# Two routed-expert layers: order of index reads, gathers and low parts, splits by halves, and one memory unit moved

## The diff under test

SyncE reads one index before the first transfers and the other three before the third expert's. ScalarE and VectorE split each unit in two halves of columns. The group counts get a semaphore of their own, and five of eight gather steps stand ahead of the first expert, three behind its first product. VectorE's low part of a gathered expert's hidden block goes ahead of the next split; the groups' results are split by halves. Dummy products are put into the routers, ahead of the last scatter and of the first output projection. The memory's value unit and memory head 3 move behind the sums of squares of layer 0, whose output projection reads from XTH and XTL.

```diff
             def moe(layer):                     # SyncE
-                first = [sp.value_load(GI[0:1, p:p + 1], min_val=0, max_val=EXPERTS - 4) for p in range(4)]
+                first = []
+                def read_order(ps):
+                    for p in ps:
+                        first.append(sp.value_load(GI[0:1, p:p + 1], min_val=0, max_val=EXPERTS - 4))
...
+                read_order(range(1))
                 for c in range(EXPERTS + 1):
+                    if c == 2:
+                        read_order(range(1, 4))
...
             def mem_beside(layer, PN, PT):      # TensorE
                     if r == 0:
+                        if layer == 0:
+                            mem_scores(0, QM0, (3,))
                         mem_turn(PN, (0, 1))
...
+            def stay_awake(products):
+                for _ in range(products):
+                    pe.matmul(PB[:, 0, :], CTH[:, 0, 0:P], CTH[:, 0:2, :], start=True, stop=True)
...
             def scatter(p):
-                pe.wait_ge(s["yg_lo"], n.next("yg"))
+                n.next("yg", 2)
                 for t in range(NT):
                     for h in range(2):
+                        if t == 0:
+                            pe.wait_ge(s["yg_lo"], n.at("yg") - 1 + h)
...
                 for k in range(KC):             # router logits
+                    if k in (2, 4, 6):
+                        stay_awake(1)
...
                 mm.then_inc(s["rt_full"], 1)
+                claim(0, counted=False)
+                stay_awake(4)
                 pe.wait_ge(s["oh_ready"], layer + 1)
                 for t in range(NT):
-                    pe.matmul(Y[:, 0, 64:68], ONES[:, :], OH[:, t, :], start=t == 0, stop=t == 1)
+                    mm = pe.matmul(Y[:, 1, 512:516], ONES[:, :], OH[:, t, :], start=t == 0, stop=t == 1)
+                mm.then_inc(s["cnt_full"], 1)
...
+                stay_awake(10)
                 pe.wait_ge(s["sel_ready"], layer + 1)
-                for k in range(KC):
+                gather(range(5))
...
                         cols_T(0, new=c == 0)
                         if c == 0:
+                            gather(range(5, KC))
+                            slot_gates()
                             read(1)
                         cols_T(1)
...
+                claim(0, counted=False)
+                stay_awake(10)
                 scatter(3)
...
-            side = [..., ("Tm", 1), ("Nm", 2)]
+            side = [..., ("Tm", 1), ("Nm", 3)]
...
-            out_rows(first=3, between=mem_beside(0, PN0, PT0))
+            side_unit(8)
+            pe.wait_ge(s["ss_read"], 3)
+            for _ in range(6):
+                pe.matmul(Y[:, 1, 512:1024], CTH[:, 0, 0:P], CTH[:, 0:2, :], start=True, stop=True)
+            out_rows(first=3, between=mem_beside(0, PN0, PT0), ah=XTH, al=XTL)
...
             def split(k=1, i=0):                # ScalarE
-                    act.activation(HI[:, slot, 0:w], RAW[:, slot, 0:w], ACT.Copy).then_inc(s["w_hi"], 1)
+                    for half in (slice(0, w // 2), slice(w // 2, w)):
+                        act.activation(HI[:, slot, half], RAW[:, slot, half], ACT.Copy).then_inc(s["w_hi"], 1)
...
-                split()
-                gather_scaled(range(2, KC))
+                gather_scaled((2, 3, 4))
                 table(SILU_SET)
                 split(2)
+                gather_scaled((5, 6, 7))
+                split()
...
             def split(k=1, i=0):                # VectorE
-                    dve.wait_ge(s["w_hi"], n.u + 1 + i * RING)
-                    dve.tensor_tensor(LO[:, slot, 0:w], RAW[:, slot, 0:w], HI[:, slot, 0:w].bitcast(F32),
-                                      ALU.subtract).then_inc(s["w_split"], 1)
+                    for half in range(2):
+                        dve.wait_ge(s["w_hi"], 2 * n.u + 1 + half + i * (2 * RING))
+                        c = slice(half * (w // 2), half * (w // 2) + w // 2)
+                        ins = dve.tensor_tensor(LO[:, slot, c], RAW[:, slot, c], HI[:, slot, c].bitcast(F32), ALU.subtract)
+                        if half:
+                            ins.then_inc(s["w_split"], 1)
...
                 for c in range(EXPERTS):        # VectorE, experts
-                    if c > 4:
-                        hidden(c - 1)
                     used()
...
                         if c % 4 == 0 and c > 4:
                             group_low(c // 4 - 1)
+                        if 4 <= c < EXPERTS - 1:
+                            hidden(c)
                         if c < EXPERTS - 1:
                             split()
```

More of the change, by code:

```diff
@@ L126, in build_kernel @@
         z_full sp_act sp_ready la_full ea_done am_ready so_full log_a
-        rt_full r_dve r_act gt_ready gt_sb oh_ready gi_ready sel_ready xg_full xg_f xg_hi xg_lo gw_full gw_sb ht_full st_ready yg_full yg_hi yg_lo y_last
+        rt_full r_dve r_act gt_ready gt_sb oh_ready gi_ready sel_ready xg_full xg_f xg_hi xg_lo gw_full gw_sb cnt_full ht_full st_ready yg_full yg_hi yg_lo y_last
         h_mul h_gb h_hi h_lo
@@ L385, in rows, with out_rows @@
                 mm.then_inc(s["w_used"], 1)
-            def out_rows(first=4, between=None):
+            def out_rows(first=4, between=None, ah=CTH, al=CTL):
                 yclaim(0)
@@ L394, in out_rows @@
                         pe.wait_ge(s["ct_lo"], n.next("ct"))
-                    rows(CTH, CTL, 2 * r, r == 0, r == 3)
+                    rows(ah, al, 2 * r, r == 0, r == 3)
                     if between is not None:
@@ L590, in moe, with gather @@
                     claim(b, counted=False)
+                stay_awake(10)
                 pe.wait_ge(s["sel_ready"], layer + 1)
                 x0 = KC * layer
-                for k in range(KC):
[L594 to L599, removed]
+                def gather(ks):
+                    for k in ks:
+                        if k >= 2:
+                            pe.wait_ge(s["xg_f"], x0 + k - 1)
+                        for t in range(NT):
+                            mm = pe.matmul(PB[:, 2 + k % 2, 0:SLOTS], XN[:, t, k * P:(k + 1) * P], SEL[:, t, :],
+                                           start=t == 0, stop=t == 1)
+                        mm.then_inc(s["xg_full"], 1)
+                gather(range(5))
                 pe.wait_ge(s["gt_ready"], layer + 1)
@@ L603, in moe, with slot_gates @@
                 mm.then_inc(s["rt_full"], 1)
[L604 to L609, removed]
+                def slot_gates():
+                    pe.wait_ge(s["xg_f"], x0 + KC - 1)
+                    for p in range(1, 4):
+                        for t in range(NT):
+                            mm = pe.matmul(PB[0:CAPS[p], 2, 4 * p:4 * p + 4], SEL[:, t, OFFS[p]:OFFS[p] + CAPS[p]],
+                                           F1[:, t, :], start=t == 0, stop=t == 1)
+                    mm.then_inc(s["gw_full"], 1)
                 for c in range(EXPERTS + 1):
@@ L686, in blk @@
                 return v[:, b * P:(b + 1) * P]
-            side = [("N", 2), ("N", 3), ("N", 0), ("T", 1), ("T", 2), ("T", 3), ("T", 0), ("Tm", 1), ("Nm", 2)]
+            side = [("N", 2), ("N", 3), ("N", 0), ("T", 1), ("T", 2), ("T", 3), ("T", 0), ("Tm", 1), ("Nm", 3)]
             def side_unit(j):
@@ L701, in _ @@
             for m, B in enumerate(LEVELS + [2 * P], 2):
-                side_unit(m - 1)
+                if m < 9:
+                    side_unit(m - 1)
                 pe.wait_ge(s["m_high"], m - 1)
@@ L710, in _ @@
                     level(m, [(j * P, blk(M, 2 * j), blk(M, 2 * j + 1)) for j in range(6)])
-            mem_scores(0, QM0)
+            mem_scores(0, QM0, (0, 1))
             yclaim(0, True)
@@ L722, in _ @@
                     mm.then_inc(s["o_full"], 1)
+            mem_scores(0, QM0, (2,))
             for j in range(3):
@@ L1023, in mem_transposed, with mixed @@
                     act.activation(PT[h], PB[:, h, :], ACT.Copy).then_inc(p_free[h], 1)
-            def mixed(c, src):
-                act.activation(CTH[:, c:c + 2, :], src, ACT.Copy).then_inc(s["ct_hi"], 1)
+            def mixed(c, src, hi=CTH):
+                act.activation(hi[:, c:c + 2, :], src, ACT.Copy).then_inc(s["ct_hi"], 1)
             def ffn(chunks, peel, gated):
@@ L1110, in group_high @@
                 def group_high(p):
-                    act.activation(YG[0][0:CAPS[p], :], PB[0:CAPS[p], 2:4, :].rearrange("p a b -> p (a b)"), ACT.Copy)\
-                        .then_inc(s["yg_hi"], 1)
+                    for h in range(2):
+                        act.activation(YG[0][0:CAPS[p], h * 512:(h + 1) * 512], PB[0:CAPS[p], 2 + h, :], ACT.Copy)\
+                            .then_inc(s["yg_hi"], 1)
                 act.wait_ge(s["r_dve"], n.next("rd"))
@@ L1185, in side_unit @@
                 used()
-                b = (2, 3, 0, 1, 2, 3, 0, 1, 2)[j]
+                b = (2, 3, 0, 1, 2, 3, 0, 1, 3)[j]
                 if j < 3:
@@ L1198, in _, with level_exp @@
```

(71 more changed lines are left out.)

## The computation

```python
mixed = concatenate([seq_out, memory_attention(qm, mem_k, mem_v)])   # 768 + 256 columns
x = post_norm(x, mixed @ w_o[layer], ...)
probs_g = softmax(x @ w_group + b_group); g_idx = top-1 group (of 4)
in_group = (x @ w_router + b_router) of that group                   # 4 experts
w_top, e_local = top-2 of softmax(in_group), renormed; gate = p_group * w_top
h = silu(x @ w_gate[e]) * (x @ w_up[e])                              # 16 experts, 1024 -> 256
y = sum over e of (h * gate[e]) @ w_down[e]                          # 256 -> 1024
x = post_norm(x, y, ...)
```

## Where the time went without the edit

| | before |
|---|---|
| median of 3 runs | 1849.78 us (1849.26 to 1850.37) |
| profiled execution | 1853.43 us, span 1851.7 us |
| mean granted TensorE clock | 0.968 |
| TensorE matmul busy | 1709.7 us (92%) |
| VectorE busy | 1043.3 us (56%) |
| ScalarE busy | 859.6 us (46%) |
| read from HBM | 314.84 MB, 171 GB/s over the span |

### One profiled run, no edit

One profiled execution on the slowest core, in us unless ns is written; L12 is line 12 of the kernel. 1 busy time (PEld: TensorE's weight loads), 2 busy tenths in 40 slices (PEclk: granted clock), 3 DMA queues, 4 the chain that ended last, 5 costly groups with the idle time before them and its releaser, 6 DMA issues.

```text
span 1851.7 us, 28032 instructions
## 1 busy us (share of the span) xinstructions
PE 1709.7 (92%) x11718; PEld 1570.3 (85%) x11718; DVE 1043.3 (56%) x1062; ACT 859.6 (46%) x919; POOL 95.8 (5%) x127
## 2 busy tenths in 40 slices
PE   6998898888988897879999999999999999989998
PEld 6996698776977797768999887899989998979997
DVE  4764557666555567666445564554454446654544
ACT  4545444555553445544443574533454434443333
POOL 8000003000200021000000000000000000000000
PEclk9998899999989999999999999999999999999999
DMA  7530267885510658874555442455545554536552
GB/s 233 176 109 35 92 209 226 276 272 167 180 46 1 223 189 287 272 245 145 185 191 188 137 153 70 159 182 181 182 159 183 189 194 158 181 117 206 181 182 91
DMA packets 236745, 317.19 MB, mean 171 GB/s; under 512 B 5561, under 2 KB 210704, under 8 KB 236656
## 3 DMA queue, kind: packets, MB, share of 16 engines
q1 hardware_dynamic: 234080, 309.09, 50.9%
q0 software_dynamic: 2576, 6.83, 1.4%
HBM read 314.84 MB, written 1.06 MB: 171 GB/s over the span
## 4 chain that ended last, share of the span: by engine, by line
PE 81%; DVE 9%; ACT 6%; issue 2%; DMA 1%; SPq 0%; ACTq 0%; DVEq 0%
PE PB L344 17%; PE PB L346 16%; PE PB L345 16%; PE Y L344 7%; PE Y L345 7%; PE Y L346 6%; DVE LO L1437 4%; ACT HI L941 4%; PE PB L521 2%; PE PB L523 1%; PE PB L522 1%; PE Y L682 1%; DMA RAW<-in_w_gate 1%; PE PB L410 1%; DVE ST L1502 1%
## 5 line engine op out<-in xcount | busy, mean ns | idle before, releaser
L1437 DVE TENSOR_TENSOR LO<-RAW,HI 128x2048 fp32r<-128x2048 f32 (+1 forms) x297 | 684.8, 2309 | 489.5 <-ACT HI L941 488.9
L941 ACT ACTIVATE HI<-RAW 128x2048 fp32r<-128x2048 f32 (+1 forms) x297 | 557.1, 1880 | 329.4 <-PE PB L346 199.0
L344 PE MATMUL PB<-XTH,HI 128*128 128x256 f32 x2128 | 606.6, 285 | 11.1 <-DVE XTL L1475 6.7
L345 PE MATMUL PB<-XTL,HI 128*128 128x256 f32 x2128 | 603.6, 284 | 0.0
L346 PE MATMUL PB<-XTH,LO 128*128 128x256 f32 x2128 | 603.5, 284 | 0.0
L344 PEld LDWEIGHTS PB<-XTH,HI 128*128 128x128 f32 x2128 | 409.8, 193 | 16.8 <-DVE XTL L1475 7.9
L345 PEld LDWEIGHTS PB<-XTL,HI 128*128 128x128 f32 x2128 | 409.9, 193 | 1.6
L346 PEld LDWEIGHTS PB<-XTH,LO 128*128 128x128 f32 x2128 | 409.8, 193 | 0.0
L344 PE MATMUL Y<-HI,HH 128*128 128x512 f32 x384 | 150.5, 392 | 2.7 <-DVE HL L1446 2.6
L345 PE MATMUL Y<-LO,HH 128*128 128x512 f32 x384 | 149.9, 390 | 0.0
L346 PE MATMUL Y<-HI,HL 128*128 128x512 f32 x384 | 149.5, 389 | 0.0
(11 more groups left out here) (398 smaller groups left out, 2276.0 us busy)
## 6 DMA issues: line engine op xcount, KB each, us to landing
RAW<-in_w_gate SPq DMA_DIRECT2D x32, 1024.0 KB, 5.5
RAW<-in_w_up SPq DMA_DIRECT2D x32, 1024.0 KB, 5.5
RAW<-in_w_down SPq DMA_DIRECT2D x32, 1024.0 KB, 5.0
RAW<-in_ffn_pre_w_gate SPq DMA_DIRECT2D x22, 1024.0 KB, 5.3
RAW<-in_ffn_pre_w_up SPq DMA_DIRECT2D x22, 1024.0 KB, 5.3
RAW<-in_ffn_pre_w_down SPq DMA_DIRECT2D x22, 1024.0 KB, 4.9
RAW<-in_ffn_post_w_gate SPq DMA_DIRECT2D x22, 1024.0 KB, 5.4
RAW<-in_ffn_post_w_up SPq DMA_DIRECT2D x22, 1024.0 KB, 5.3
```

Of the source, the lines that this page charges most:

```text
L344: pe.matmul(out_ap, ah, bh, start=start, stop=False)
L345: pe.matmul(out_ap, ah, bl, start=False, stop=False)
L941: act.activation(HI[:, slot, 0:w], RAW[:, slot, 0:w], ACT.Copy).then_inc(s["w_hi"], 1)
L1437: dve.tensor_tensor(LO[:, slot, 0:w], RAW[:, slot, 0:w], HI[:, slot, 0:w].bitcast(F32), ALU.subtract).then_inc(s["w_split"], 1)
```

## Forecast, written ahead of the run

The prediction took TensorE to set the time in the dense stages, with gains where it waits or runs slowly: 28 + 4 + 10 + 7 = 49 us, so 1801 us, range 1784 to 1822 us.

## Measured

Run time went down by 0.76%.

The kernel after takes 1835.59 us (median of 6, 1834.90 to 1842.23) against 1850.07 us of the kernel before in the same comparison (median of 6): a ratio of 0.9924, 95% interval 0.9908 to 0.9940, faster by 14.5 us.

What follows compares the result with a forecast made beforehand.

Steps and rivals of the forecast that it cites:

- Routers: Both layers' routers: fewer index reads, later gathers and the earlier first split gain 5 us per layer, 10 us in all.
- fewer index reads: Routers: of four index reads ahead of the first weight transfer three leave, worth 1.6 us.
- gathers behind the first expert's first product: Routers: the first expert's products no longer follow 4.02 us of gathers; about half come later, at a higher clock.
- an earlier first split: Routers: the first weight unit is split earlier; counted within the 5 us per layer, without a size of its own.
- Gathered experts: Twelve gathered experts in each of two layers: 28 us from shorter waits for HL, and 4 us for the scatters.
- HL's place and the halves: Gathered experts: HL ahead of the 2.29 us low part, chain of 4.2 us down to about 3.5 us; 28 us.
- the scatters: Gathered experts: the scatters' halves overlap, gaining 4 us.
- that ceiling: Gathered experts: not all wait is won, as DMA share is already 0.83; at full share 3 MB take about 9.6 us.
- First mixer: Ahead of the first output projection: the moved memory unit fills TensorE's 5.7 us wait and dummies keep the clock; 7 us.
- the clock of the first rows of weights: First mixer: dummy products keep the clock for the first rows of weights, counted within the 7 us.
- The feared price of 594 more instructions: Dense stages, opposing case: 297 more instructions per engine, 0.15 us each, cost 45 us, ending near 1870 us; slower 0.02.

## Looking back

### Why the prediction was wrong

Forecast were 1801 us in 1784 to 1822 us; measured 1835.59 us. The direction was right, the size was not: 14.5 us instead of 49 us. What was gained comes in the main from the gathered experts, whose two stretches became 20.4 us shorter in the profiles. **The main cause of the shortfall is that both routers became slower, while a gain was forecast for them: together they lost 12.6 us, a miss of 22.6 us.**

- *Routers: 10 us of gain were forecast, from fewer index reads, from gathers behind the first expert's first product and from an earlier first split.* The stretch of the router with the first two experts, from the output projection to the first down product, went from 56.68 to 63.61 us in layer 0 and from 57.69 to 63.35 us in layer 1. Two parts of the change did that, and each was taken out alone. The dummy products stand in TensorE's own order on the path from the logits to the sort, and as they need a free bank, TensorE waits 1.71 us ahead of the logits instead of 0.21 us; without the routers' dummy products the kernel took 1825.43 us, 10.2 us less, of which 6.0 us lie in the routers by the profiles. ScalarE's first high part was put behind five gather steps and a table load, so it began 10.2 us after the transfer's issue, before 5.6 us; with the old order of the first split the kernel took 1825.34 us, 8.1 us of the gain lying in the routers, and with both undone 1813.85 us, 21.7 us below the kernel after. The forecast took the first split to come earlier with the transfer and never read the new order on ScalarE; and its sum for the routers had no term for their dummy products at all. That fewer index reads stand ahead of the first transfer was right: from VectorE's index to the issue pass 1.15 us in layer 0, before 2.80 us. But the dummy products put off the index itself, so that the issue came 19.4 us behind the output projection, before 17.8 us and without the dummy products 15.0 us. With both undone the router stretches are 2.6 and 2.4 us shorter than before the change: even so the routers give 5 us, half of the 10 us.
- *Gathered experts: 28 us from HL's place and the halves, 4 us from the scatters.* The mechanism was right and the size was off: 20.4 us. With HL (the low part of the hidden block) put ahead of the next split and nothing else changed, these stretches gave 18.3 us and the whole time 17.6 us; with the units split by halves and nothing else changed, the stretches gave 10.8 us. Their sum is not reached, as the transfers then hold the experts. The forecast named that ceiling, but reckoned with 9.6 us for every expert and with scatters on top. With only half of each gathered expert's weights transferred and the same splits and products, the two stretches fell from 141.1 to 129.6 us and the kernel to 1814.52 us. After the change the stream ran at a share of 0.94 with 316 GB/s over 50 us, and a transfer among these experts took 7.08 us; over the kernel those of the experts' up units took 6.7 us in the median, before 5.5 us. The gain was also not spread over the experts as forecast: at the first two gathered experts of layer 0 the waits for HL rose from 6.0 to 10.2 us, and behind them they fell from 16.7 to 5.7 us. Of the 4 us for the scatters little came. TensorE waited only ahead of the last scatter of a layer, 2.43 us, and after the change ten dummy products take 2.45 us there (the rows stand below this list); from the last down product to the end of the last scatter pass 4.3 us in layer 0, before 5.0 us.
- *First mixer: 7 us, from a wait of 5.7 us that the moved memory unit fills and from the clock of the first rows of weights.* Nearly right: the front up to the end of layer 0's output projection gained 11.3 us, of which the split by halves alone brings 5.3 us, so about 6 us are the moved unit and its neighbours (a difference of two runs, not a run of its own). The six dummy products there were not taken out alone.
- *The halves were counted only among the gathered experts.* This left out those 5.3 us of the front. That they arise where the recurrence's levels wait for their side units is not shown by a run of its own.
- *The feared price of 594 more instructions on ScalarE and VectorE, up to 45 us.* It did not come: with the split by halves alone the half of the kernel behind the second layer of experts took 1011.20 us, before 1012.03 us; in the dense stages VectorE takes 2.36 us for a unit in two halves and 2.29 us for a whole one. Why that part lost 3.2 us after the change stays open; its code is the same in the runs made from the kernel after, where it took 1012.0 to 1015.3 us.

TensorE ahead of the last scatter of layer 0, before the change and after it:

```profile
441.01 0.49 PE L562 MATMUL Y<-XTH,XTL 64*128 64x512 f32 x1 [2.43 <-DVE XTL L1446]
```

```profile
424.15 2.45 PE L524 MATMUL PB<-CTH 128*128 128x512 f32 x10
```

The Trainium skill ("ScalarE: Activation LUTs", What ACT_TABLE_LOAD costs) gives about 1283 ns for a table load; the trace agrees with 1.28 us, which here lies directly ahead of the first high part.

### What to carry to other kernels

When work is reordered on several engines, read the new order of each engine up to the first use of what was made earlier: an earlier transfer is worth nothing if the engine that takes it over has been given something else first. Dummy products belong only where TensorE would wait anyway, and the bank they write must already be free. Two cures of one wait do not add up once the next limit, here the transfers, is near: run each alone and one experiment that lifts that limit.

### What the runs showed of the hardware

Dummy products did not keep the clock through the logits and the counts. Before the change the stretch of the logits had the full clock of 2.4 GHz; after it, with three dummy products between them and 1.71 us of waiting ahead, the stretch has 0.64, and the next one 0.50, which is the level of 1.2 GHz, while TensorE was busy for 6.85 of 7 us and 8.00 of 8 us. With the routers' dummy products taken out the logits are back at 0.94. Behind the ten dummy products ahead of the gathers the clock is 0.94; without them, in the stretch of the gathers, 0.74. The logits before, then the logits and the gathers without dummy products, then the gathers of the kernel after:

```profile
201.00:206.00 5.00, 4.47 (x39) 4.18 (x37) 4.36 (x9) 4.00 (x8) 0.00 (x0) 1.00 0.00 0
```

```profile
190.00:195.00 5.00, 4.68 (x39) 4.37 (x37) 4.37 (x9) 4.00 (x8) 0.00 (x0) 0.94 0.00 0
201.00:208.00 7.00, 6.89 (x22) 4.84 (x22) 3.49 (x23) 2.61 (x6) 0.00 (x0) 0.74 1.04 329
```

```profile
207.00:212.00 5.00, 5.00 (x22) 3.62 (x21) 1.94 (x12) 2.42 (x5) 0.00 (x0) 0.94 1.09 362
```

Beside GpSimd's multiplications and additions a half of a unit takes VectorE nearly three times its usual time. From the timelines of the kernel after, VectorE and then GpSimd:

```profile
294.97 3.42 DVE L1489 TENSOR_TENSOR LO<-RAW,HI 128x1024 fp32r<-128x1024 f32 x1
...
298.71 6.33 DVE L1489 TENSOR_TENSOR LO<-RAW,HI 128x1024 fp32r<-128x1024 f32 x2
```

```profile
294.04 3.27 POOL L2313 TENSOR_TENSOR X<-X,LNGB 128x1024 f32<-128x1024 f32 x1
297.27 3.40 POOL L2312 TENSOR_TENSOR X<-XN,LNGB 128x1024 f32<-128x1024 f32 x1
```

VectorE before the change, at the same place:

```profile
297.24 4.03 DVE L1437 TENSOR_TENSOR LO<-RAW,HI 128x2048 fp32r<-128x2048 f32 x1 [0.40 <-ACT HI L941]
...
301.58 8.49 DVE L1437 TENSOR_TENSOR LO<-RAW,HI 128x2048 fp32r<-128x2048 f32 x2
```

A half takes 1.24 us on average over the kernel, and here about as long as the GpSimd instruction beside it. Before the change a whole unit took 4.03 us there, and after it the two halves of a unit take 6.33 us. So the halves cost time in this stretch, which is where the first gathered experts lie. TensorE's waits from 295 to 326 us, before and after:

```profile
PE PB L521 <- DVE HL L1446: 6.0, 2, 3.9
```

```profile
PE PB L536 <- DVE HL L1499: 10.2, 2, 6.9
```

With the split by halves alone these waits are 9.0 us, and with half the bytes for the gathered experts 4.7 us, so the transfers have a part in them. The Trainium skill ("SBUF — State Buffer", SBUF: two separate sides) describes a port pair that VectorE and GpSimd hold one at a time for a whole instruction; the trace agrees with that: the half that began at 294.97 us ended at 298.39 us, 1.1 us behind the end of the GpSimd instruction that began before it.
